# Latent mLSTM rounds: VectorE adds the causal mask of a round directly behind the weighting of the round before

## What was changed

`masked(1)` follows `weighted(0)` ahead of the loop, and in the loop `masked(q + 2)` follows `weighted(q + 1)`, in front of the last three tiles of `consume(q)`. Before, `masked(q + 1)` stood at the head of loop step q. No operation is added or taken away, and the other engines' lists are as they were.

```diff
             weighted(0)
+            masked(1)
             dve.wait_ge(ctx_num_out, 8)
             row_stats([(NL, h) for h in range(H)])
...
             for q in range(8):
-                if q + 1 < 8:
-                    masked(q + 1)
                 if q == 4:
                     for s in range(4):
                         dve.wait_ge(state_stored[s], 2 * 16 if s < 2 else 16)
                 consume(q, (0,))
                 if q + 1 < 8:
                     weighted(q + 1)
+                if q + 2 < 8:
+                    masked(q + 2)
                 consume(q, range(1, NL))
                 if q % 2 == 1:
                     dve.wait_ge(unit_out, 4 * q + 4)
```

## The program it belongs to

```python
log_d = jnp.where(causal, b[..., :, None] - b[..., None, :] + ic[..., None, :], -jnp.inf)
log_inter = b + m[..., None]
m_t = jnp.maximum(log_inter, jnp.max(log_d, axis=-1))
s = jnp.einsum('bhtd,bhsd->bhts', qc, kc) * jnp.exp(log_d - m_t[..., None])
w_inter = jnp.exp(log_inter - m_t)
num = jnp.einsum('bhts,bhsd->bhtd', s, vc) + w_inter[..., None] * jnp.einsum('bhvk,bhtk->bhtv', C, qc)
den = jnp.sum(s, axis=-1) + w_inter * jnp.einsum('bhk,bhtk->bht', n, qc)
h = num / jnp.maximum(jnp.abs(den), jnp.exp(-m_t))[..., None]
```

## Baseline

| | |
|---|---|
| time, median of 3 executions | 1141.56 us (1140.91 to 1143.66) |
| time of the profiled execution | 1137.68 us |
| span of the profiled execution | 1135.5 us |
| TensorE (PE) busy | 1077.3 us, 95% of the span |
| VectorE (DVE) busy | 711.5 us, 63% |
| ScalarE (ACT) busy | 477.8 us, 42% |
| latent rounds, 461.00 to 559.30 us: PE, DVE, ACT busy | 90.25, 59.03, 30.29 of 98.30 us |
| the same: mean granted clock of TensorE, share of full speed | 0.95 |

### Its profile

One profiled execution on the slowest core, in us unless ns is written; L12 is line 12 of the kernel. 1 busy time (PEld: TensorE's weight loads), 2 busy tenths in 40 slices (PEclk: granted clock), 3 DMA queues, 4 the chain that ended last, 5 costly groups with the idle time before them and its releaser, 6 DMA issues.

```text
span 1135.5 us, 15870 instructions
## 1 busy us (share of the span) xinstructions
PE 1077.3 (95%) x6008; PEld 923.6 (81%) x6009; DVE 711.5 (63%) x1022; ACT 477.8 (42%) x594; POOL 85.4 (8%) x108
## 2 busy tenths in 40 slices
PE   5899999999999999999899999989999999999994
PEld 1589889999999997766789988887888888888771
DVE  5898885511222114466766557588378989889828
ACT  0631212113243223322642120234468888898805
POOL 3000000000000000000002210010011111212030
PEclk9999999999999999999999999889999999999997
DMA  8756532212222262303450052334679999999772
GB/s 342 314 186 222 192 123 75 78 38 93 75 74 75 74 203 93 103 19 85 137 203 1 1 214 119 151 137 153 283 299 386 412 404 397 417 421 426 299 276 108
DMA packets 43601, 218.87 MB, mean 193 GB/s; under 512 B 3705, under 2 KB 19301, under 8 KB 31385
## 3 DMA queue, kind: packets, MB, share of 16 engines
q1 hardware_dynamic: 35721, 191.66, 43.9%
q0 software_dynamic: 4512, 14.90, 3.7%
q10 hardware_dynamic: 3316, 11.58, 2.7%
HBM read 196.56 MB, written 21.57 MB: 192 GB/s over the span
## 4 chain that ended last, share of the span: by engine, by line
PE 83%; DVE 9%; DMA 3%; ACT 3%; issue 1%; SPq 1%; POOL 0%; DVEq 0%; POOLq 0%; ACTq 0%
PE bank L1005 22%; PE bank L1007 22%; PE bank L1006 22%; PE bank L1148 3%; PE bank L996 3%; DMA z<-x_cols 2%; PE bank L1162 1%; DMA z<-h_d,a_col 1%; PE bank L1065 1%; PE bank L1339 1%; PE bank L1164 1%; DVE r L1717 1%; PE bank L1305 1%; DVE r L1714 1%; PE bank L1264 1%
## 5 line engine op out<-in xcount | busy, mean ns | idle before, releaser
L1005 PE MATMUL bank<-hT_hi,w_hl 128*128 128x320 f32 x704 | 218.5, 310 | 0.0
L1006 PE MATMUL bank<-hT_lo,w_hl 128*128 128x320 f32 x704 | 217.6, 309 | 0.0
L1007 PE MATMUL bank<-hT_hi,w_hl 128*128 128x320 f32 x704 | 217.5, 309 | 0.0
L1465 DVE TENSOR_TENSOR w_hl<-r,w_hl 128x1024 fp32r<-128x1024 f32 x52 | 63.2, 1222 | 138.7 <-ACT w_hl L691 138.7
L1005 PEld LDWEIGHTS bank<-hT_hi,w_hl 128*128 128x128 f32 x704 | 132.1, 188 | 6.1 <-issue 6.0
L1006 PEld LDWEIGHTS bank<-hT_lo,w_hl 128*128 128x128 f32 x704 | 132.2, 188 | 0.0
L1007 PEld LDWEIGHTS bank<-hT_hi,w_hl 128*128 128x128 f32 x704 | 132.2, 188 | 0.0
L691 ACT ACTIVATE w_hl<-r 128x1024 fp32r<-128x1024 f32 x52 | 54.1, 1052 | 94.1 <-PE bank L1007 94.1
L1897 DVE TENSOR_TENSOR g_hl<-z,g_hl 128x2048 fp32r<-128x2048 f32 x32 | 72.0, 2287 | 19.1 <-ACT g_hl L874 19.1
L1897 DVE TENSOR_TENSOR d_hl<-z,d_hl 128x2048 fp32r<-128x2048 f32 x30 | 67.4, 2288 | 17.3 <-ACT d_hl L874 17.3
L1556 DVE SCALAR_TENSOR_TENSOR z<-z,cond 128x512 f32<-128x512 f32 x112 | 75.4, 739 | 0.0
(11 more groups left out here) (364 smaller groups left out, 2242.1 us busy)
## 6 DMA issues: line engine op xcount, KB each, us to landing
z<-w_gate_rows SPq DMA_DIRECT2D x16, 2048.0 KB, 11.0
z<-w_up_rows SPq DMA_DIRECT2D x16, 2048.0 KB, 10.8
z<-w_down_rows SPq DMA_DIRECT2D x16, 2048.0 KB, 10.6
r<-w_in_blocks SPq DMA_DIRECT2D x26, 1024.0 KB, 4.8
z<-w_ada_blocks SPq DMA_DIRECT2D x8, 2048.0 KB, 8.9
y_d<-r ACTq DMA_DIRECT2D x17, 512.0 KB, 10.6
y_d<-zeros SPq DMA_DIRECT2D x1, 4608.0 KB, 19.8
r<-w_ada_blocks SPq DMA_DIRECT2D x4, 1024.0 KB, 8.4
```

The lines of the kernel that those rows point to most:

```text
L1005: MM(dst, sta(0), mov(0), start=start, stop=False)
L1006: MM(dst, sta(0), mov(1), start=False, stop=False)
L1007: return MM(dst, sta(1), mov(0), start=False, stop=stop)
L1465: V.tensor_tensor(w[:, f % 2, 1], raw[f // 2][:, :, (f % 2) * P:(f % 2 + 1) * P], w[:, f % 2, 0].bitcast(F32), ALU.subtract).then_inc(w_lo, 1)
```

## Timing with the edit

Run time went down by 1.1%.

| | before | after |
|---|---|---|
| time, median of 4 executions | 1141.24 us | 1129.76 us (1127.21 to 1130.93) |
| ratio after to before, 95% interval | | 0.9893 (0.9869 to 0.9916) |
| time of the profiled execution | 1137.68 us | 1130.59 us |
| span of the profiled execution | 1135.5 us | 1128.3 us |

The account below looks back on a forecast made before the run. A loop VectorE, ScalarE, VectorE, TensorE was taken to bound the latent rounds; 6.3 us idle and 5.6 us clock make 11.9 us, less a little for buffer waits, giving 1130.3 us, range 1126.5 to 1136.5.

Parts of the forecast that it names:

- The idle term: Rounds 3, 5 and 7 of the latent rounds: VectorE's waits for exponentials, 2.1 us each, would go, 6.3 us.
- a little: Unquantified deduction from the summed gain of 11.9 us for waits between buffers.
- The upper end of the range: 1136.5 us: the idle time alone is gained, with TensorE's clock still falling.
- The clock term: Two blocks of score products and the last round's eight products would run at full clock: 2 x 1.96 + 1.7 = 5.6 us.
- The way to a slower kernel: Masks ahead of row finishings make TensorE wait for banks in all seven rounds: 4.8 us added, 1146.4 us; slower: 0.03.

## Afterwards

### Why the prediction was right

The main cause of the measured outcome is that the masks of rounds 3, 5 and 7 no longer wait behind the row finishing (`consume`) and, above all, the head statistics of the odd round before them. ScalarE's exponentials of those rounds therefore end before VectorE needs them, TensorE isn't kept idle for them, and its clock doesn't fall. The rounds fell from 98.13 to 86.62 us, and the kernel from 1141.24 to 1129.76 us.

- **Which rounds.** It was said that only the three odd masks lie on the path. With these alone moved the rounds took 86.6 us and the kernel 1131.27 us; with only those of rounds 2, 4 and 6 moved it took 1141.62 us, the time of before. An even round has slack because TensorE computes a new head's scores in the meantime: for round 4, before, ScalarE was done at 501.0 us, and VectorE, which first had to wait for products behind these scores, began the weighting at 506.8.
- **What limits then.** It was said that the exponentials would be done about 2.2 us ahead of the weighting, held only by the release of their buffer. After the change ScalarE was released by the products that end with that buffer and finished at 507.57 us, and the weighting began at 509.77. With the odd masks put behind the row finishing but still ahead of the statistics, about 3 us later, a wait of 0.26 us was left of 2.12, the rounds took 87.25 us, and the kernel took 1128.68 us, the same gain within its interval. So the head statistics alone made most of the wait, and the row finishing the rest.
- **The idle term: 6.3 us forecast, 5.5 measured.** The forecast took VectorE's three waits of 2.1 us for TensorE's idle time. TensorE's idle time in the rounds fell from 8.05 to 2.54 us: of the old waits (2.13 twice, 3.26 in round 7 and some short ones) only 0.94 in round 7 is left, and three waits of 0.53 us for a bank are new (3 x 0.53 + 0.94 = 2.53). They come with the odd masks standing ahead of the row finishing that frees the bank: with the odd masks alone moved they were there, with these behind the row finishing they weren't. The forecast took off only "a little" for such waits. (The upper end of the range, 1136.5 us, was called the idle time alone; 1141.56 less 6.3 is 1135.3.)
- **The clock term: 5.6 us forecast, 6.0 measured, but only some 4.9 of it the clock.** TensorE's busy time for the same products fell from 90.08 to 84.08 us. That most of this is the clock and not something that came with the new order was shown by leaving every mask in its place and filling TensorE's waits with products that nobody uses: VectorE still waited 7.3 us, the granted clock in the rounds was 1.00 instead of 0.95, the blocks of scores took 7.13 us instead of 8.83, and the kernel took 1134.59 us, ratio 0.9937 (0.9916 to 0.9958). In the rounds that took 4.9 us off without any shorter wait in VectorE, a little under half of the 11.5. The rest isn't the clock: with the odd masks just ahead of the statistics the granted clock was 1.00 as well, and yet the busy time was 85.24 us, and a score block behind a wait of 0.28 us took 7.13 us. So of the 1.96 us that the forecast gave to the clock in each block, 0.26 comes with a wait in front of it even at the full clock, and 1.70 is the clock. The Trainium skill, page "TensorE: Matmul & The Clock Gate", section "What's actually happening", names two levels, 1.2 and 2.4 GHz, chosen by how busy TensorE has been; the trace agrees: behind the idle 2.13 us the first four records of the block took 3.36 us (the row below), 0.84 each, where sixteen in a row took 6.87, 0.43 each.

```profile
494.25 3.36 PE L1148 MATMUL bank<-z 128*128 128x512 f32 x4 [2.13 <-DVE r L1717]
```

- **The way to a slower kernel.** It would have had TensorE wait 0.69 us for banks in all seven rounds. It did so in three, for 0.53 us each, and this was far less than the change gave.
- **What was given back.** The forecast had no term for the work behind the rounds. Since the last products end earlier than ScalarE's normalisation (7.48 us, L809), TensorE's next stage now waits for ScalarE once for 0.51 us more. From the first product of the Fourier branch to the first of that branch's projection it took 20.8 us (545.05 to 565.87) instead of 20.1 (559.12 to 579.24), so 0.7 us is lost there.
- **What was luck.** The forecast of 1130.3 us lies 0.5 us from the median. One term was 0.8 us too large, the other 0.4 too small, and 0.7 us was lost where the forecast had no term; and the interval of the measured gain is 9.6 to 15.0 us. The mechanism was right; so close a hit is partly chance.
- **What stays open.** The spans of the two profiled executions differ by 7.2 us and not by 11.5. That of before took 1137.68 us, 3.6 below the median of its kernel, so it isn't a typical one. In the trace of after the rounds began 2.6 us earlier (458.38 against 460.97 us), though nothing ahead of them was changed: in the first 60 us the granted clock was 1.00 there and 0.97 before, and with any other set of masks moved the rounds began at 461.4 to 461.7 us. On the other side, the part of the span behind the scaling of the rows ahead of the experts, which starts at 764.8 us, was 370.7 us, against 374.8 behind 753.5 after the change. In all six traces of this case an earlier start went with a longer part: 373.4 to 374.8 us in the three that began it by 756.3 us, 368.6 to 371.5 in the three that began it at 764.1 or later. Why this is so wasn't tried, and six single executions don't settle it. The medians fell by as much as the rounds.

### What to carry to other kernels

Where two engines hand work to and fro, look in each queue for the small operation that releases the other engine, here a mask of 0.69 us, and move it ahead of work that nobody waits for. It need not go all the way: here the place just ahead of the statistics gave the same gain within its interval. A wait that keeps TensorE idle is priced at its length and at what the products behind it take longer: here 5.5 and 6.0 us, some 4.9 of the latter by the lower clock. Before moving all copies of an operation, ask for each round which one is on the path: three of seven were.

### What the hardware showed

- Idle times of 0.28, 0.53, 0.94 and 1.33 us and (filled) 0.42 us in front of products left TensorE at its full clock in these traces (granted clock 1.00 in the rounds); those of 2.13 and 3.26 us in the kernel before were followed by products at half speed, and so were those of 2.13, 2.14 and 3.26 us with only the even masks moved. No idle time in between occurred in the rounds.
- The lower clock behind a wait is a separate cost that can be bought off without shortening VectorE's wait: two unneeded products (1.88 us of TensorE) in each of three waits, and one more in the last, made the kernel faster by 0.6%.
- At the full clock too, a block of scores behind a wait of 0.28 or 0.42 us took 7.13 us in the chain of waits, and one without a wait in front of it 6.87.
